# Seeding the sums in PSUM and rounding the last rows in the tail of a mixture-of-experts kernel

## The diff under test

The banks become four pairs (`banks`), each holding one tile's 1024 columns. For tiles 0 to 2, the gated biases are written alone, VectorE adds the loaded sums to them in PSUM while the last down products run (`seed_sums`), and the spreading products then accumulate on top. The squares and scales of these tiles read PSUM. Tile 3 keeps its add on VectorE. The last rows are made as a rounded high part (ScalarE, `y_hi`) and a rounded remainder (VectorE, `y_lo`), `spread` is written as fp32r, and each spreading product becomes two, all first halves of the tiles ahead of all second halves.

```diff
-_jobs("b2", 8, "V")
...
-for _n, _b in enumerate((4, 5, 0, 1, 2, 3, 6, 7)):
-    BANK[f"b2{_n}"] = _b
+TILE_BANKS = (2, 0, 1, 3)
...
@@ -196,7 +194,8 @@
         def sem(name):
             return ctx.enter_context(nc.semaphore(name))
 
-        bank = [ctx.enter_context(nc.psum_tensor(f"bank{i}", [P, 512], F32)) for i in range(8)]
+        banks = [ctx.enter_context(nc.psum_tensor(f"banks{i}", [P, 1024], F32)) for i in range(4)]
+        bank = [banks[i // 2][:, i % 2 * 512:(i % 2 + 1) * 512] for i in range(8)]
 
 
         ring = large("ring", RING * CH)[:, :].rearrange("p (s n) -> p s n", s=RING)
@@ -329,7 +328,8 @@
         at[0] = 2304 + SEQ
         gate_3 = oneh.rearrange("p i k e -> p (i k e)")[:, 0:3 * NT * E].rearrange("p (i v e) -> p i v e", i=NT, v=3)
 
-        spread = big[5][:, 0:SEQ].rearrange("p (i t) -> p i t", i=NT)
+        spread = rounded("spread", "big5", 0, NT, P)
+        y_hi, y_lo = (v[:, :, :].rearrange("p k t -> p (k t)") for v in (x_hi, x_lo))
         last_t, last_key = big[5][:, SEQ:SEQ + 1], big[5][:, SEQ + 1:SEQ + 1 + NT]
         assert at[0] <= 3072
         top_v = sb("top_v", [P, NT, 8])
...
@@ -1000,11 +1002,11 @@
                     act.wait_ge(*done(i, c))
                 act.activation(u_t, bank[0][:, :], ACT.Silu, scale=SIG_ALPHA).then_inc(u_ready, 1)
 
-            def results(i, d, last=False):
+            def results(i, d):
                 if d == 0:
-                    act.wait_ge(moved, i * 32 + (16 if last else 32))
+                    act.wait_ge(moved, i * 32 + 32)
                     act.wait_ge(gate_here, i + 1)
-                act.wait_ge(*done(i, LAST.index(D1 + d) if last else D1 + d))
+                act.wait_ge(*done(i, D1 + d))
                 act.activation(ye[:, d * NC5:(d + 1) * NC5], bank[6 + d][:, :], ACT.Copy,
                                scale=gate_1[:, 0:1]).then_inc(y_empty, 1)
 
@@ -1045,8 +1047,11 @@
                         act.activation(b2_hl, b2_s, ACT.Copy).then_inc(b2_rounded, 1)
                     if c == 7:
                         round_acts(i, 1)
-                results(i, 0, True)
-                results(i, 1, True)
+                act.wait_ge(gate_here, i + 1)
+                for d in range(2):
+                    act.wait_ge(*done(i, LAST.index(D1 + d)))
+                    act.activation(y_hi[:, d * NC5:(d + 1) * NC5], bank[6 + d][:, :], ACT.Copy,
+                                   scale=gate_1[:, 0:1]).then_inc(y_rounded, 1)
 
             act.sem_inc(y_empty, 2)
             act.wait_ge(tab_ready, 1)
@@ -1068,9 +1073,12 @@
             last_item(n)
 
             for i in range(NT):
-                act.wait_ge(*emptied(f"b2{2 * i + 1}"))
-                act.activation(ring[:, ring_slot(FIRST + i), 0:D], tot[i], ACT.Square,
-                               accum_out=ss[:, i:i + 1]).then_inc(fsq, 1)
+                if i < NT - 1:
+                    act.wait_ge(tail_done, NT + i + 1)
+                else:
+                    act.wait_ge(last_summed, 2)
+                act.activation(ring[:, ring_slot(FIRST + i), 0:D], banks[TILE_BANKS[i]][:, :] if i < NT - 1 else tot[i],
+                               ACT.Square, accum_out=ss[:, i:i + 1]).then_inc(fsq, 1)
 
 
         @block.vector
@@ -1464,12 +1472,29 @@
                         combine(i, 1, L1 + 1)
                     if c == 7:
                         split_acts(i, 1)
+
+                def seed_sums(n):
+
+                    b = bank[2 * TILE_BANKS[n // 2] + n % 2]
+                    dve.wait_ge(sum_in[n // 2], 16)
+                    dve.wait_ge(biased, n + 1)
+                    TT(b, b, tot[n // 2][:, n % 2 * NC5:(n % 2 + 1) * NC5], ALU.add).then_inc(sums_seeded, 1)
+
+                for n in range(4):
+                    seed_sums(n)
                 step(dve.tensor_copy(last_t, get_i[:, bass.ds(i, 1)]))
                 for t in range(NT):
                     last = TS(last_key[:, t:t + 1], last_t, float(SLOT_0 - t * P), None, ALU.add)
                 step(last)
-                TT(spread, con("slot_id").unsqueeze(1).to_broadcast([P, NT, P]), bc(last_key, P), ALU.is_equal)\
+                TT(spread[:, :, :], con("slot_id").unsqueeze(1).to_broadcast([P, NT, P]), bc(last_key, P), ALU.is_equal)\
                     .then_inc(spread_ready, 1)
+                for n in range(4, 6):
+                    seed_sums(n)
+                for d in range(2):
+                    v = slice(d * NC5, (d + 1) * NC5)
+                    dve.wait_ge(y_rounded, d + 1)
+                    STT(y_lo[:, v], bank[6 + d][:, :], gate_1[:, 0:1], y_hi[:, v].bitcast(F32), ALU.mult, ALU.subtract)\
+                        .then_inc(y_split, 1)
 
             split_first(2)
             split_first(3)
@@ -1486,25 +1511,19 @@
             dve.nop()
             last_item(n)
 
-            def summed(i):
-
-                dve.wait_ge(sum_in[i], 16)
-                for m in range(2):
-                    dve.wait_ge(*full(f"b2{2 * i + m}"))
-                    dst = tot[i][:, m * NC5:(m + 1) * NC5]
-                    TT(dst, bk(f"b2{2 * i + m}")[:, :], dst, ALU.add).then_inc(dve_emptied, 1)
-
             def scaled(i, cols):
+                src = tot[i] if i == NT - 1 else banks[TILE_BANKS[i]]
                 dve.wait_ge(frstd, i + 1)
-                STT(tot[i][:, cols], tot[i][:, cols], rs[:, i:i + 1], gvec[:, cols], ALU.mult, ALU.mult)\
+                STT(tot[i][:, cols], src[:, cols], rs[:, i:i + 1], gvec[:, cols], ALU.mult, ALU.mult)\
                     .then_inc(fin_ready, 1)
 
+            dve.wait_ge(sum_in[NT - 1], 16)
+            for m in range(2):
+                v = slice(m * NC5, (m + 1) * NC5)
+                dve.wait_ge(tail_done, NT * (m + 1))
+                TT(tot[NT - 1][:, v], bank[6 + m][:, :], tot[NT - 1][:, v], ALU.add).then_inc(last_summed, 1)
             dve.wait_ge(gfin_in, 16)
             for i in range(NT - 1):
-                summed(i)
-            scaled(0, slice(0, D))
-            summed(NT - 1)
-            for i in range(1, NT - 1):
                 scaled(i, slice(0, D))
             for v in range(2):
                 scaled(NT - 1, slice(v * NC5, (v + 1) * NC5))
@@ -1813,15 +1832,21 @@
             def down(d, half, s, i, r=None):
                 products(bank[6 + d][:, :], a_hi, a_lo, KQ * half, s, i, half == 0, half == 1, r)
 
-            def gated_biases(n):
-
-                MM(bk(f"b2{n}")[:, :], gTs[:, n // 2 * P:(n // 2 + 1) * P], b2_hl[:, n % 2 * NC5:(n % 2 + 1) * NC5],
-                   start=True, stop=False)
-
-            def last_rows(n):
-
-                MM(bk(f"b2{n}")[:, :], spread[:, n // 2, :], ye[:, n % 2 * NC5:(n % 2 + 1) * NC5],
-                   start=False, stop=True).then_inc(bank_full, 1)
+            def gated_biases(n, alone):
+
+                return MM(bank[2 * TILE_BANKS[n // 2] + n % 2][:, :], gTs[:, n // 2 * P:(n // 2 + 1) * P],
+                          b2_hl[:, n % 2 * NC5:(n % 2 + 1) * NC5], start=True, stop=alone)
+
+            def last_rows(i, half):
+
+                b, v = bank[2 * TILE_BANKS[i] + half], slice(half * NC5, (half + 1) * NC5)
+                if i < NT - 1:
+                    pe.wait_ge(sums_seeded, 2 * i + half + 1)
+                else:
+                    gated_biases(2 * i + half, False)
+                for y, end in ((y_hi, False), (y_lo, True)):
+                    last = pe.matmul(b[:, :], spread[:, i, :], y[:, v], start=False, stop=end, skip_group_check=i < NT - 1)
+                last.then_inc(tail_done, 1)
 
             def last_item(i):
                 for p, c in enumerate(LAST):
@@ -1842,9 +1867,9 @@
                         pe.wait_ge(b2_rounded, 1)
                         pe.wait_ge(b2_split, 1)
                         for n in range(5):
-                            gated_biases(n)
+                            gated_biases(n, True).then_inc(biased, 1)
                         pe.wait_ge(a_split, i * 2 + 2)
-                        gated_biases(5)
+                        gated_biases(5, True).then_inc(biased, 1)
                     if c < D0:
                         gate_up((1, 0, 1)[c // 2], half, s, i)
                     elif c < G0:
@@ -1853,12 +1878,11 @@
                     else:
                         down(half, 1, s, i, FIRST + c)
                 pe.wait_ge(spread_ready, 1)
-                for n in range(8):
-                    if n < 2:
-                        pe.wait_ge(y_empty, i * 2 + (3 + n))
-                    if n >= 6:
-                        gated_biases(n)
-                    last_rows(n)
+                for half in range(2):
+                    pe.wait_ge(y_rounded, half + 1)
+                    pe.wait_ge(y_split, half + 1)
+                    for t in range(NT):
+                        last_rows(t, half)
 
             def item(i):
```

(2 more changed lines are left out.)

## The computation

```python
x = x + merged @ w_out[layer]
h2 = rms_norm(x, norm_ffn_g[layer])
x = x + moe_ffn(h2, router_w[layer], router_b[layer], expert_w1[layer], expert_b1[layer],
                expert_w2[layer], expert_b2[layer])
return rms_norm(x, norm_final_g)
...
def expert_block(args):
    xb, e = args
    gu = xb @ w1[e] + b1[e]
    return clamped_swiglu(gu) @ w2[e] + b2[e]
...
y = segment_sum(y_rows[dest] * gate_sorted[:, None], tok_sorted, num_segments=n_tok)
```

## Where the time went without the edit

| what | number |
|---|---|
| time, median of three runs | 1648.22 us (1648.14 to 1648.82) |
| profiled execution: its time, its span | 1647.2 us, 1645.4 us |
| TensorE busy, share of the span | 1605.0 us, 98% |
| VectorE, ScalarE, GpSimd busy | 78%, 63%, 30% |
| last four down products start | 1627.26 us |
| keys and compare for `spread` (VectorE L1467 to L1471) | 1622.23 to 1623.47 us |
| spreading products and two biases, first start to last end | 1628.17 to 1635.86 us |
| loads of the sums issued (L547), longest to landing | 1605.3 to 1606.7 us, 6.3 us |
| chain of waits: on the spreading products (L1823) | 5.35 us from 1628.33 us on |
| last transfers issued | 1640.67 us |

### Profiler output for the unedited kernel

How to read it: one execution, slowest core, us unless ns; L and a number is a source line. 1 busy time by engine, 2 the same in 40 slices (tenths; PEclk the granted TensorE clock), 3 DMA queues, 4 the chain that set the end, 5 groups by cost and what they waited for, 6 DMA issues and landing times.

```text
span 1645.4 us, 23201 instructions
## 1 busy us (share of the span) xinstructions
PE 1605.0 (98%) x7833; PEld 1336.0 (81%) x7833; DVE 1286.0 (78%) x1035; ACT 1029.7 (63%) x835; POOL 487.7 (30%) x393
## 2 busy tenths in 40 slices
PE   6999999999979999999999999999999999999997
PEld 5899888878857888888888888888888888888885
DVE  5644541265578899999899999899999899999986
ACT  4232232253337777777777777777777777777774
POOL 3969993000011322222222222232222232222220
PEclk9999999999989999999999999999999999999999
DMA  5231122235359999999999999999999999999992
GB/s 224 79 107 52 52 103 77 77 128 205 115 202 411 367 368 373 374 368 362 376 367 370 366 372 371 369 371 372 368 368 367 369 374 372 365 375 362 385 324 103
DMA packets 76612, 473.46 MB, mean 288 GB/s; under 512 B 14187, under 2 KB 14323, under 8 KB 23008
## 3 DMA queue, kind: packets, MB, share of 16 engines
q1 hardware_dynamic: 64544, 450.27, 71.5%
q0 software_dynamic: 9104, 16.87, 4.2%
q10 hardware_dynamic: 2928, 5.83, 1.0%
HBM read 465.72 MB, written 22.74 MB: 297 GB/s over the span
## 4 chain that ended last, share of the span: by engine, by line
PE 91%; DVE 4%; DMA 3%; issue 1%; POOL 1%; ACT 1%; POOLq 0%; DVEq 0%; ACTq 0%
PE bank L1803 20%; PE bank L1804 20%; PE bank L1807 20%; PE bank L1542 16%; PE bank L1562 3%; PE bank L1753 2%; DMA big<-h_rows,get 2%; PE bank L1785 2%; PE bank L1795 2%; PE bank L1791 2%; PE bank L1644 1%; DVE w_lo L1092 1%; PE bank L1633 1%; DMA ring<-wt 1%; PE bank L1742 0%
## 5 line engine op out<-in xcount | busy, mean ns | idle before, releaser
L1338 DVE TENSOR_TENSOR w_lo<-ring,w_hi 128x2048 fp32r<-128x2048 f32 x380 | 864.2, 2288 | 67.2 <-ACT w_hi L967 61.5
L967 ACT ACTIVATE w_hi<-ring 128x2048 fp32r<-128x2048 f32 x379 | 727.5, 1920 | 261.6 <-PE bank L1807 261.5
L1803 PE MATMUL bank<-w_hi,x_hi 128*128 128x512 f32 x1024 | 399.8, 390 | 0.3 <-DVE x_lo L1351 0.3
L1804 PE MATMUL bank<-w_hi,x_lo 128*128 128x512 f32 x1024 | 399.7, 390 | 0.0
L1807 PE MATMUL bank<-w_lo,x_hi 128*128 128x512 f32 x1024 | 274.2, 390 | 0.0
L1804 PEld LDWEIGHTS bank<-w_hi,x_lo 128*128 128x128 f32 x1024 | 192.3, 188 | 40.9
L1807 PEld LDWEIGHTS bank<-w_lo,x_hi 128*128 128x128 f32 x1024 | 192.3, 188 | 40.2
L1803 PEld LDWEIGHTS bank<-w_hi,x_hi 128*128 128x128 f32 x1024 | 192.5, 188 | 39.1 <-DVE x_lo L1351 0.8
L740 POOL DMA_INDIRECT sums<-big,put x31 | 49.7, 1604 | 564.2 <-ACT big L1008 564.2
L1803 PE MATMUL bank<-w_hi,a_hi 128*128 128x512 f32 x512 | 202.5, 395 | 0.0
L1804 PE MATMUL bank<-w_hi,a_lo 128*128 128x512 f32 x512 | 199.7, 390 | 0.0
(11 more groups left out here) (317 smaller groups left out, 2053.6 us busy)
## 6 DMA issues: line engine op xcount, KB each, us to landing
ring<-we SPq DMA_DIRECT2D x384, 1024.0 KB, 7.0
ring<-wt SPq DMA_DIRECT2D x33, 1024.0 KB, 4.9
big<-x ACTq DMA_DIRECT2D x8, 512.0 KB, 7.3
sums<-big SPq DMA_DIRECT2D x4, 512.0 KB, 2.8
h_rows<-big SPq DMA_DIRECT2D x4, 512.0 KB, 2.8
big<-dmask SPq DMA_DIRECT2D x1, 1024.0 KB, 13.1
big<-sums SPq DMA_DIRECT2D x2, 512.0 KB, 3.9
ring<-sums SPq DMA_DIRECT2D x2, 512.0 KB, 5.9
```

Of the source, the lines that this page charges most:

```text
L967: act.activation(w_hi[hi_slot(s)], ring[:, ring_slot(FIRST + c), :], ACT.Copy).then_inc(w_rounded, 1)
L1338: TT(w_lo[slot], ring[:, slot, :], w_hi[hi_slot(s)].bitcast(F32), ALU.subtract).then_inc(w_split, 1)
L1803: MM(dst, hi[:, k0 + k, :], w_h[:, k, :], start=(first and k == 0), stop=False)
L1804: MM(dst, lo[:, k0 + k, :], w_h[:, k, :], start=False, stop=False)
```

## Forecast, written ahead of the run

The prediction took float32 last-row products on TensorE, then a chain of adds, squares and scales, as the bound. The last scale starting near 1637.8 us, not 1639.89, takes 2.1 us off 1648.22: 1646.1 us, range 1645.1 to 1647.6.

## On the chip

The edit hardly moved the run time (-0.22%).

The changed kernel takes 1645.4 us (median of 20 runs) against 1648.88 us (median of 20 runs): ratio 0.9978, 95% interval [0.9972, 0.9984], which is 3.6 us faster (2.6 to 4.6). Its profiled execution took 1645.16 us, with a span of 1643.4 us. The kernel before had a median of 1648.22 us in the three runs that stand ahead of the prediction and of 1648.88 us in these twenty.

A forecast was written before the change was run, and what follows sets the result against it.

The forecast's parts named there:

- The sign: For the whole kernel, the prediction claimed a faster time: 2.1 us off 1648.22 us, or 0.13%.
- A change within 0.2%: For the whole kernel's time, chance 0.84; faster by over 0.2% had 0.11, slower by over 0.2% had 0.05.
- the transfers: At the kernel's end, the transfers were claimed to stay as they were, with no gain or cost.
- rounded spreading products run at 0.23 us, not 0.9 us, and TensorE starts no later: Behind the last down products, sixteen rounded products and two biases take about 4.1 us on TensorE instead of about 7.7.
- the six seeds take 0.69 us each in VectorE's idle time: On VectorE, free at 1622.31 us, six seeding adds cost 0.69 us each; first remainder ends about 1628.3, as down products end.
- The danger named (1.2 us a seed): Strongest way to slower: PSUM seeds take 1.2 us each, not 0.69; TensorE starts 3 us late, kernel takes 1649.2 us.
- the squares follow every 1.25 us, so the fourth starts 2.0 us earlier: After the sums, squares no longer wait for adds: 1.06 us plus accumulator read each; fourth starts at 1634.8, not 1636.83.
- the stretched GpSimd operation (1.17 us) may cost 0.4 us more or 0.7 us less: On GpSimd near the end, the operation stretched to 1.17 us beside a VectorE scale may come back or vanish.
- the last scale starts 2.1 us earlier and the end moves with it: At the kernel's end, the last scale starts near 1637.8 us, not 1639.89, taking 2.1 us off 1648.22.

## Review

### Why the prediction was right or wrong

The prediction was 1646.1 us, 2.1 us faster, with a range of 1645.1 to 1647.6 us. Measured were 1645.4 us and a gain of 3.6 us (2.6 to 4.6). The sign held; the gain came out at 1.7 times the forecast. That the time fell into the range is partly luck: the prediction counted from 1648.22 us, the kernel before had a median of 1648.88 us in the twenty runs compared, and the measured ratio taken from 1648.22 us gives 1644.6 us, below the range. A change within 0.2%, given a chance of 0.84, was missed by a hair (-0.22%, interval -0.28 to -0.16%). Two terms of the sum were too small, the transfers did not stay as they were, and one step named the wrong end.

**The main cause.** A tail is here the distance from the start of the last four down products to the end of the span; small times count from that start, those above 1600 us from the start of the span. GpSimd's last operation, the power of the last tile's root, starts 3.90 us earlier (8.15 us instead of 12.05), and the launch's end hangs on it: GpSimd's closing drain, its last wait before the barrier that ends the program, begins there and lasts 5.92 us in both kernels. The tail is 3.86 us shorter (14.28 instead of 18.14). Of the 3.9 us, 2.9 are the earlier square of the last tile and nearly 1.0 the root operations, which are no longer held back. With eight idle operations added behind the last power, 3.01 us long, the launch ended 3.11 us later though the stores were done as early as without them; with the last root of the kernel before moved to VectorE the tail fell from 18.14 to 16.41 us though the last scale came only 0.42 us earlier; there the stores set the end.

**Step: rounded spreading products run at 0.23 us, not 0.9 us, and TensorE starts no later. Right.** In the changed kernel sixteen products and two biases take 4.3 us, forecast 4.1. The first starts 0.91 us behind the start of the last four down products in both kernels, and tile 0's square starts at 3.62 us, predicted 3.74. With the last rows put back to float32 alone, the tail was 17.40 us, so 3.12 us of the gain were gone.

**Step: the six seeds take 0.69 us each in VectorE's idle time. Right, a little high.** Four take 2.48 us instead of 2.8, as they follow each other every 0.60 us, and the first remainder is ready 0.5 us before TensorE needs it, not just then (the forecast's own terms add up to 1628.4 us, not 1628.3). The danger named (1.2 us a seed) did not come. Without the seeds, and with squares and scales still from PSUM, the tail was 16.19 us: the seeds are worth 1.9 us.

**Step: the squares follow every 1.25 us, so the fourth starts 2.0 us earlier. Too small by 0.9 us.** They follow every 1.00 us: the read of the accumulator starts before the square's modelled end (1633.67 us, where the square runs from 1632.74 for 1.03 us), and the next square starts 0.09 us behind that read. Adding the two durations left the overlap out, 0.25 us in each of three intervals; another 0.1 us is the first square, which came that much earlier than forecast. The kernel before shows the same overlap: square at 1636.83 for 1.06 us, read at 1637.79. The fourth square starts at 6.63 us, 2.94 us earlier than before.

**Step: the stretched GpSimd operation (1.17 us) may cost 0.4 us more or 0.7 us less. The wrong way to treat it.** It was left as noise about zero; it is regular, and it went away whole, 0.98 us with the power behind it. A VectorE scale with both tensor operands in SBUF (tile and gain) holds a GpSimd root operation that starts beside it until the scale ends: 1.28 us for 0.19. From PSUM it does not. In the changed kernel two scales from PSUM run from 1634.96 to 1637.43 us, and the root operations beside them keep 0.19 and 0.55 us. With the seeds kept and only the scales of tiles 0 to 2 read from SBUF the tail was 17.15 us instead of 14.28, scale and root taking turns every 2.0 us. Without seeds it was 19.32 us from SBUF, slower than the kernel before, and 16.19 us from PSUM, with the adds at the same places. So reading PSUM, which the prediction priced at nothing for the scales, is worth about 3 us here. The Trainium skill has this rule in "SBUF — State Buffer", section "Who interferes with whom": a VectorE instruction with two SBUF inputs contends with a GpSimd instruction that reads SBUF, one with at most one SBUF input, outside the two-port modes, does not. The traces agree, with the numbers above.

**Step: the last scale starts 2.1 us earlier and the end moves with it. Wrong in both halves.** The last scale starts 3.22 us earlier (9.41 instead of 12.63 us), although it now waits for the scale of tile 2 to end on VectorE (the last root is ready at 1637.82 us, the scale starts at 1638.53). And the end did not hang on it: in the kernel before SyncE had all stores 2.0 us before the end. The scale's delay behind its root therefore costs nothing as long as the stores are done before the drain; in the changed kernel they are done at 13.8 us and the drain at 14.1, so both now end nearly together. The transfers, which the prediction held fixed, changed too: the last two stores took 2.9 us each to land instead of 2.1, so SyncE had all stores only 2.4 us earlier. Had the stores set the end in both kernels, the gain would by estimate have been these 2.4 us, close to the forecast of 2.1; why the stores took longer was not tested.

The parts overlap: taken alone, 3.12 (rounding), 2.87 (scales from PSUM) and 1.91 us (seeds) sum to 7.9 us, twice the gain, since each of them, left out, is enough to delay the last root. Without any one of the three, 1.9 us or more of the gain is gone; shares of the 3.9 us can't be given. Whether seeds would pay with float32 rows was not run.

### What to carry to other kernels

Look at what the closing barrier waited for before pricing a change of the tail: the engine whose drain is long sets the end by its last instruction, even a 128x1 one, and moving that instruction earlier or elsewhere can pay more than speeding the stores. Here that was GpSimd, with 5.9 us. Where small GpSimd operations sit between VectorE operations on the path, count how many SBUF tensors each VectorE operation reads; in these runs the second one was paid by GpSimd. Take intervals of repeated instructions from start to start, not from the sum of their durations.

### What the runs showed of the hardware

- GpSimd's closing drain took 5.91 to 5.92 us in seven of eight profiles, counted from the start of its last power (0.55 us long), whatever the other engines did; behind the added operations it took 5.30 us, counted from 0.2 us after the last of them ended. In all it ended 5.4 to 5.5 us after GpSimd's last operation, while VectorE's drain ended with VectorE's last operation. SyncE's own drain is 0.013 us. The Trainium skill, "VectorE: DVE Perf Modes", section "The DRAIN you can't avoid", gives about 12 ns for the boilerplate drains of the preamble and postamble, on all five engines. The drains here stand at a line of the program: SyncE's is of that size, GpSimd's is not.
- GpSimd's small operations that started beside a VectorE scale of 1024 columns from SBUF took 1.17 to 1.28 us instead of 0.19, until the scale's end, and a power 1.41 us instead of 0.55; beside the scales of 512 columns two took 0.71 and 0.58 us. A power that had started 0.09 us before such a scale kept its 0.55 us (kernel before, 1634.23 us).
- Seeding PSUM by VectorE and accumulating rounded products on top of it costs nothing visible: four adds that read and write PSUM take 2.48 us, the same 0.6 us each from start to start as adds into SBUF. A matmul, that of the gated biases, had written each bank first.
- The start of the last four down products lies between 1626.85 and 1629.49 us in eight profiles. It differs by 2.2 us even between the kernel before and the same kernel with only its last root moved, whose work ahead of the tail is the same; why was not examined. The whole spread is two thirds of the gain, so single spans could not have settled this case, and distances within the tail did.
